# Loads of the token blocks held to two in flight, and two small reorderings around a head's scores

## The edit

Three edits. The load of token block k, for k from 2 on, is asked for only when block k - 2 has landed. In the opening, the turned sample values ("vt") come right behind the second value tile instead of behind the third. For j = 2, 4 and 6, two own tiles stand between "vs" and "vt", and the one behind the next query tile ("qa") is gone; to fit this, the casts of the value panels are queued one step later, that is behind the first of the two own tiles.

```diff
-    s = [("kk", 0), ("qa", 0), ("norm", 0), ("v", 0), ("bc", 0), ("v", 1), ("ro", 0), ("v", 2), ("vt", 0), ("v", 3), ("ro", 1)]
+    s = [("kk", 0), ("qa", 0), ("norm", 0), ("v", 0), ("bc", 0), ("v", 1), ("vt", 0), ("ro", 0), ("v", 2), ("v", 3), ("ro", 1)]
     for j in range(1, DH):
         h, t = j - 1, 4 * j
-        s += ([("ka", j)] if j > 1 else []) + ([("vs", j // 2)] if j % 2 == 0 else []) + take(1)
+        s += ([("ka", j)] if j > 1 else []) + ([("vs", j // 2)] if j % 2 == 0 else []) + take(1 + (j % 2 == 0))
         s += [("vt", j // 2)] if j % 2 == 0 else []
         s += [("S", h), ("E", 2 * h), ("v", t), ("E", 2 * h + 1), ("v", t + 1)] + ([("ro", j)] if j > 1 else [])
         s += [("W", h), ("v", t + 2), ("v", t + 3)]
-        s += [("T", h), ("qa", j), *take(1), ("O", h)]
+        s += [("T", h), ("qa", j), *take(j % 2), ("O", h)]
...
     if kind == "va" and i >= 2:
-        return SCHEDULE.index(("vs", i // 2))
+        return SCHEDULE.index(("vs", i // 2)) + 1
...
         for k in range(1, KD):
+            if k >= 2:
+                sp.wait_ge(x_loaded[k - 2], 16)
             sp.dma_start(x_raw[:, k, :], ins["x_t"][k]).then_inc(x_loaded[k], 16)
```

## The program it belongs to

```python
xn = rms_norm(hp, norm_mix_g[l])
qa, ka, va, qr, kr, vr, gr, g_a, g_b = project_in(xn, w_in[l], pos_p)
oa = diff_attn_prompt(qa, ka, va, lam)      # 8 heads of two 64-wide keys, values of 128
...
s = jnp.einsum('bqhcd,bkhcd->bhcqk', q, k).astype(F32) * (DIFF_HEAD_DIM ** -0.5)
s = jnp.where(mask[None, None, None], s, NEG_INF)
p = jax.nn.softmax(s, axis=-1)
w = p[:, :, 0] - lam * p[:, :, 1]
return jnp.einsum('bhqk,bkhe->bqhe', w.astype(v.dtype), v)
```

## The kernel as it stood

| | |
|---|---|
| time, median of 3 | 747.44 us |
| the profiled execution's own time | 747.39 us |
| its span, slowest of the cores (core 1) | 745.6 us |
| spans of cores 0 to 7 | 745.3, 745.6, 743.3, 744.2, 745.5, 742.8, 742.9, 744.9 us |
| TensorE busy | 733.0 us, 98% |
| VectorE, ScalarE busy | 285.9 us, 174.2 us |
| chain that ended last: share of TensorE | 93% |
| loads of token blocks 1 to 7: median from request to landing | 10.6 us |
| DMA rate over the first 60 us | 197 GB/s mean |

### One profiled run, no edit

How to read it: one execution, slowest core, us unless ns; L and a number is a source line. 1 busy time by engine, 2 the same in 40 slices (tenths; PEclk the granted TensorE clock), 3 DMA queues, 4 the chain that set the end, 5 groups by cost and what they waited for, 6 DMA issues and landing times.

```text
span 745.6 us, 13578 instructions; the slowest of 8 cores (742.8 to 745.6 us)
## 1 busy us (share of the span) xinstructions
PE 733.0 (98%) x5796; PEld 709.0 (95%) x5796; DVE 285.9 (38%) x614; ACT 174.2 (23%) x334; POOL 67.5 (9%) x115
## 2 busy tenths in 40 slices
PE   7999999999999999999999999999999999999996
PEld 7999999989998999999999999999989999999996
DVE  3866171544517165454443452111654312111001
ACT  5733231232314132220101026442110021000111
POOL 0000000000000000220202043200000012222100
PEclk9999999999999999999999999999999999999998
DMA  8733412412242235351515166417988799999971
GB/s 238 252 112 90 126 59 85 124 58 62 57 124 61 66 114 173 114 156 42 170 33 166 56 198 201 140 57 226 319 237 270 244 315 312 331 288 281 280 222 30
DMA packets 39483, 120.97 MB, mean 162 GB/s; under 512 B 5248, under 2 KB 10240, under 8 KB 39168
## 3 DMA queue, kind: packets, MB, share of 16 engines
q1 hardware_dynamic: 37984, 115.38, 50.5%
q0 software_dynamic: 1152, 4.19, 1.9%
q10 hardware_dynamic: 288, 0.53, 0.3%
HBM read 116.06 MB, written 4.03 MB: 161 GB/s over the span
## 4 chain that ended last, share of the span: by engine, by line
PE 93%; DVE 3%; ACT 1%; DMA 1%; issue 1%; SPq 0%; DVEq 0%; ACTq 0%
PE psum L554 31%; PE psum L595 12%; PE psum L696 11%; PE psum L972 10%; PE psum L639 9%; PE psum L787 8%; PE psum L614 3%; PE psum L763 2%; PE psum L752 2%; PE psum L733 1%; DMA raw<-in_w_ka 1%; PE psum L742 1%; DVE w_l L520 1%; PE psum L820 0%; ACT w_h L514 0%
## 5 line engine op out<-in xcount | busy, mean ns | idle before, releaser
L554 PE MATMUL psum<-xg,raw 128*128 128x136 f32 x768 | 94.5, 280 | 0.7 <-DVE vs_all L1401 0.7
L554 PEld LDWEIGHTS psum<-xg,raw 128*128 128x128 f32 x768 | 91.2, 190 | 3.4 <-issue 2.4
L696 PE MATMUL psum<-w_h,x_hl 128*128 128x256 f32 x512 | 91.5, 282 | 1.1 <-DVE zg L1515 0.7
L595 PE MATMUL psum<-x_hl,w_h 128*128 128x344 f32 x384 | 91.4, 322 | 0.0
L696 PEld LDWEIGHTS psum<-w_h,x_hl 128*128 128x128 f32 x512 | 78.0, 188 | 6.6 <-issue 3.5
L520 DVE TENSOR_TENSOR w_l<-raw,w_h 128x1024 fp32r<-128x1024 f32 x30 | 37.5, 1266 | 90.1 <-ACT w_h L514 87.5
L696 PE MATMUL psum<-w_l,x_hl 128*128 128x256 f32 x256 | 71.5, 279 | 0.0
L595 PEld LDWEIGHTS psum<-x_hl,w_h 128*128 128x128 f32 x384 | 66.1, 188 | 0.0
L595 PE MATMUL psum<-x_hl,w_l 128*128 128x344 f32 x192 | 61.4, 320 | 0.0
L554 PE MATMUL psum<-hg,raw 128*128 128x136 f32 x448 | 54.0, 279 | 0.0
L639 PE MATMUL psum<-x_hl,w_h 128*128 128x344 f32 x288 | 53.5, 321 | 0.0
(11 more groups left out here) (296 smaller groups left out, 1069.9 us busy)
## 6 DMA issues: line engine op xcount, KB each, us to landing
raw<-in_w_gu SPq DMA_DIRECT2D x28, 512.0 KB, 8.0
raw<-in_w_gr SPq DMA_DIRECT2D x16, 512.0 KB, 4.4
raw<-in_w_gate SPq DMA_DIRECT2D x16, 512.0 KB, 4.6
raw_late<-in_w_gu SPq DMA_DIRECT2D x16, 512.0 KB, 7.8
raw<-in_w_down SPq DMA_DIRECT2D x14, 512.0 KB, 6.4
raw<-in_w_vr SPq DMA_DIRECT2D x12, 512.0 KB, 6.2
raw<-in_w_pb SPq DMA_DIRECT2D x12, 512.0 KB, 6.1
raw<-in_w_qa SPq DMA_DIRECT2D x8, 512.0 KB, 5.8
```

Of the source, the lines that this page charges most:

```text
L554: last = pe.matmul(single(key)[:, 0:width], raw(n)[:, k, :], moving(k), start=k == 0, stop=k == KD - 1)
L595: last = pe.matmul(wide_thirds(key)[:, c, :], w[:, k, :], x_hl[:, k, part, c * C3:(c + 1) * C3], start=k == 0 and j == 0, stop=k == KD - 1 ...
L696: last = pe.matmul(single(key)[:, 0:2 * DV].rearrange("p (j n) -> p j n", j=2), x_hl[:, k, part, t * P:(t + 1) * P], w[:, :, k, :], start= ...
```

## Timing with the edit

The edit hardly moved the run time (+0.45%).

The changed kernel takes 750.89 us (median of 5 runs, 749.85 to 751.53); before it was 747.44 us (5 runs, 747.0 to 747.58). The ratio is 1.0045, 95% interval 1.0031 to 1.006: slower by 3.4 us (2.3 to 4.5). The times and ratios in this document leave out the executions in which one die was disturbed; they occurred with the kernel before too.

What follows compares the result with a forecast made beforehand. The prediction took TensorE, busy 98% of the span, as the bound, so only its waits could be won. 747.4 - 0.7 - 0.7 - 0.9 = 745.1 us, between 743.5 and 746.6 us.

Steps and rivals of the forecast that it cites:

- the two reorderings: Opening's "vt" moved ahead of "ro", and a second own tile at three boundaries: each forecast to gain 0.7 us.
- the held token blocks: At the first keys, TensorE waits 2.7 us for first pieces and blocks; holding later blocks back was to win about 0.9 us.
- The opening's own tile waits 0.7 us for the turned sample values: In the opening, VectorE's read-out behind key 0's turning would come some 5 us sooner with "vt" ahead; gain 0.7 us.
- at three boundaries the first value tile waits for the own tile's bank: VectorE reads the bank out behind two panel casts; a second own tile gives TensorE about 2 us more work; gain 0.7 us.
- the query tile covers the copy of the turned weights alone: In front of "O", the remaining query tile, as long as the removed own tile, covers the 1.01 us copy alone.
- Holding block 2 and later ones back should let the first pieces and block 1 land sooner: At the first keys, a shorter queue was to cut TensorE's 2.7 us of waits by about 0.9 us on the slowest core.
- Two in flight give a block about every 2 to 3 us, as fast as TensorE eats them: During the first keys, loads landing in 3.8 us with a short queue were to keep pace with TensorE.
- The prediction's strongest way to the other side: Held blocks too slow for TensorE, or value panels landing after the first keys: some 3 us lost, near 749.0 us; slower: 0.06.

## Review

### Why the prediction was wrong

The forecast was 745.1 us, faster, in a range of 743.5 to 746.6; measured were 750.89 us, slower. Of its three terms two held (0.7 us for each of the two reorderings) and one had the wrong sign (0.9 us for the held token blocks).

**The main cause.** Holding each token block until the block before the last has landed makes the loads behind the blocks late. The two value panels for the first sample product come 4.4 us later on the slowest core (second cast at 37.39 us where it was 33.03), TensorE waits 4.65 us for them, and its clock, 0.63 of full speed on average from 38 to 44 us, costs 2.4 us more. The sum fits: 4.4 us late, with first keys that end 1.8 us sooner, less the 1.6 us by which the panels were early before, make 4.6 us. With the hold put alone into the old kernel the time rose by a ratio of 1.0062 (1.0045 to 1.0078); with it taken out of the changed kernel, the two reorderings alone gave 745.39 us, 0.9974 of the old kernel; with the hold kept and only the two value panels asked for first, the wait was gone on all cores and the time was 746.24 us.

**"The opening's own tile waits 0.7 us for the turned sample values": right.** That wait of the own tile is missing from every trace that has the new order, and with the reorderings alone the read-out came 5.5 us sooner on core 1 (49.85 instead of 55.34 us), where some 5 were forecast.

**That at three boundaries the first value tile waits for the own tile's bank, 0.7 us in all, that a second own tile removes this, and that the query tile covers the copy of the turned weights alone: right.** The second own tile is read out at 98.24 us and the value tile starts at 99.48 without a wait; the 1.01 us copy ends ahead of the query tile (2.02 us). The reorderings alone gained 1.9 us (1.2 to 2.7); 1.4 were forecast.

**"Holding block 2 and later ones back should let the first pieces and block 1 land sooner ... I count only about 0.9 us": this step failed.** Its first half is partly true: on core 7 the first keys ended at 32.8 instead of 34.6 us. Over the cores it was little: the step behind the keys, less its wait, stood at 32.4 to 35.9 us (33.6 on average), and before at 32.5 to 35.4 (34.1). "Two in flight give a block about every 2 to 3 us, as fast as TensorE eats them" held on this core: block 5 landed 11.5 us after block 1, which is one block each 2.9 us. But keeping TensorE fed by blocks was not the condition. The queue carries 3 MB more behind the blocks, up to and with the value panels, and the DMA engines had been full: on core 7 from 14 to 26 us 321 to 333 GB/s and 97 to 100% busy before, 188 to 219 GB/s and 58 to 79% busy after. Up to 24 us they moved 5.0 MB where it had been 6.1. The bytes not moved then are missing at the value panels, which had a margin of 1.6 us. The prediction looked at the consumer of the loads that it held back, and not at the one of the loads behind them. In place of minus 0.9 us this edit measured plus 4.6 us (3.4 to 5.8) by itself.

**The prediction's strongest way to the other side** named this very thing, value panels that land after the first keys are done, at 749.0 us, but with 0.06. The mechanism was right and undersized: about 3 us of loss were meant to cover it, where the hold alone cost 4.6 us; the lower clock behind the wait was not in it. A look at the panels' casts before, 31.64 and 33.03 us with an idle ScalarE waiting for them, would have shown the small margin.

**The reason behind the lateness** was tested too. With all blocks asked for at once and only the loads behind them held until block 5 had landed, the panels were asked for 8.9 us later than in the old kernel and landed only 0.8 us later (core 7; 0.6 us on average over the cores); the time was 0.9982 (0.9972 to 0.9993) of the old one, against 0.9974 (0.9964 to 0.9984) with the reorderings and no hold. So the late request is not what costs. What is left is the time in which the DMA engines stand partly idle while the blocks are held. The Trainium skill says ("DMA: Bandwidth & Descriptors", "Queues, rings and completion order") that each DMA engine consumes its descriptors in ring order. The trace agrees in this: with the two panels moved ahead of 2 MB in the queue and the hold kept, the step that needs them starts between 32.5 and 33.8 us on the eight cores, where it started between 34.8 and 38.1.

**What stays open.** With the value panels first, two of eight cores in the profiled execution still lost time to the page numbers (2 KB, 19.8 us from request to landing on one core). With these moved forward as well, the hold gave 0.9991 (0.9973 to 1.001) of the old kernel and the same order without it 0.998 (0.9969 to 0.9991). In the two traces the first keys were then done 1.0 us sooner with the hold on average over the cores (33.2 against 34.2 us), about the forecast 0.9 us, but the time did not show it. Whether the hold is worth anything once nothing is late behind it is not settled, and neither is what slows single cores in some executions.

### What to carry to other kernels

When loads are held back to help the first one, price the last of the queue too: where the DMA engines are full, what they do not move is missing at a later load with a small margin (here 1.1 MB, and panels 4.4 us late), and such a margin does not stand in the list of the bottleneck engine's waits. Read it from the time at which a helper engine picks the data up against the time at which the bottleneck engine needs it. And when the bottleneck is TensorE, allow for the work behind a wait running at a lower clock: on the slowest core here 4.65 us of waiting cost 7.0.

### What the runs showed of the hardware that was not expected

The cost of a wait in clock is not the same from core to core. After the change cores 2 and 4 both waited 2.5 us at the same step (start us, us; core 2, then core 4):

```profile
36.05 1.28 PE L712 MATMUL psum<-raw,xg 128*32 128x256 f32 x16 [2.46 <-issue]
37.25 3.54 PE L554 MATMUL psum<-xg,raw 128*128 128x136 f32 x16
```

```profile
35.18 1.07 PE L712 MATMUL psum<-raw,xg 128*32 128x256 f32 x16 [2.52 <-issue]
36.18 2.12 PE L554 MATMUL psum<-xg,raw 128*128 128x136 f32 x16
```

From there to the step after next core 4 took the 2.96 us of full clock and core 2 4.58 us. The slowest of eight cores then sets the time, so such scatter counts in full: over the five runs of the changed kernel the median of all cores' spans is 746.95 us, and the median of each run's slowest core is 749.1 us.

A load of 2 KB can take longer than one of 512 KB. The page numbers, copied to all 128 partitions, took 11.2 to 19.0 us from request to landing before the change. With the value panels first they took 19.8 us on core 7, and the 512 KB mask, asked for 3.7 us behind them, 17.4 us.
